# A hybrid stream step on eight cores: BG ahead of MIX, and a third unit begun in the first output step

## The chip, the cores and the metric

One Trainium2 chip, all 8 of its NeuronCores, one launch. Each core handles 136 of the 1088 tokens and reads all weights. The time is device microseconds of the slowest core; the median over several runs is given. The profiler shows one execution core by core.

## What is computed

One layer of a streaming encoder with two gated branches, then a last RMSNorm:

```python
h = rmsnorm(x, norm_g)
proj = jnp.einsum('btd,dc->btc', h, w_in)              # D_MODEL = 2048
xa, za, v, bg, cg, zb, ga, gb = jnp.split(proj, SPLIT_IDX, axis=-1)
# branch A: trailing mean over 2/4/8/16 frames minus the frame, a linear map per group of channels
ya, new_pool = pool_mixer(xa, pool_buf, offset, w_pool_mix, pool_scale)
ya = ya * jax.nn.silu(za)                              # width 1024
# branch B: depthwise causal convolution over 3 frames
yc, new_conv = conv_mixer(cg * v, conv_buf, w_conv)
yb = bg * yc * jax.nn.silu(zb)                         # width 1024
merged = (jax.nn.sigmoid(ga + b_gate[:D_MODEL]) * jnp.einsum('bte,ed->btd', ya, w_proj_pool)
          + jax.nn.sigmoid(gb + b_gate[D_MODEL:]) * jnp.einsum('bte,ed->btd', yb, w_proj_conv))
y = rmsnorm(x + jnp.einsum('btd,de->bte', merged, w_out), final_norm_g)
```

All inputs are float32, and the result keeps nearly that accuracy: every product of a weight is taken in two parts, as told below.

## The kernel before

Tokens lie along the free dimension, channels along the 128 partitions. A *unit* is the 1 MB of weights for 128 output columns (16 k tiles of 128 x 128). A *step* multiplies two units (line 64, `STEPS`): for each of 4 channel groups ZA, ZB, XA, CG, V, MIX, BG; then for each of 8 column pairs j the *triple* GA, GB, AB (two gates and both branch projections); then 8 output steps OUT. MIX is small: its weights are 256 KB and go to PE unsplit.

Each unit but those of MIX and of the first two steps goes through three engines. SP loads it into a place of a ring of 6 to 9 places (`raw`, two in `in_m`, one in `xg`; lines 138 to 150 work out which unit takes which place). ACT makes `hi`, the unit rounded to fp32r (`weights_hi`, L554), as soon as it has landed. DVE makes `lo = raw - hi` in bf16 (`weights_lo`, L719), which also frees the place: SP waits for `lo_made` of the unit that was there before (L329), or for `unit_done` where that one went to PE as it was (L331). There are 4 `hi` and 4 `lo` buffers.

PE does a step in two halves: 32 matmuls of `hi` against the operand's high and low part side by side (`by_hi`, L367), then 32 of `lo` against the operand in bf16 (`by_lo`, L372). Then ACT copies the low sums out of PSUM (`copy_low`, L568), DVE adds high and low sums (`sum_product`, L729, L732), and what belongs to the kind follows. Each product has one of 4 PSUM places in turn; PE waits until the product four before is summed (`wait_place`).

ACT and DVE run a list that is written out by rounds, one for each step `s` (lines 684 and 973). A round has the work after the step just done (`post_1`, `post_2`, `post_3` on DVE), the work left from the step before that (`late`), and the units to be split now (`units_ahead`: two steps ahead on ACT, one on DVE), interleaved in a fixed order. For the kinds of this change:

- V: sum, `u = cg * v` (L855 to L861). One round later ACT makes six scaled copies of `u`, the taps of the convolution (L633), and copies its tails; DVE adds the taps (`add_taps`, L900) as the last thing in that round.
- MIX: PE multiplies `diff`, which DVE made after XA (L772), by weights as loaded (L361); DVE multiplies by the gate (L847); one round later ACT makes the high part and DVE the low part for the branch projection (L573, L741).
- BG: sum, product with the convolution (L868), product with SiLU of zb (L882); one round later its high and low part.
- AB: two projections, gated and added (`merge`, L779); high and low part make the *merged pair* j, k tiles 2j and 2j + 1 of the output's operand `m_op`, `m_bf`. `m_op` lies where `in_m` was.
- OUT: DVE adds the residual (L905, L907), ACT squares and scales.

The first output step (`project_out`, L474) multiplies k tiles 0 to 13 of its two units, `hi` and then `lo`, then waits for the last merged pair and does tiles 14 and 15. ACT makes the `hi` of the third output unit ahead of that merged pair and that of the fourth behind it (`less` in `units_ahead`). The last output step works unit by unit (`project_last`, L499; L916 to L922 on DVE), then come the norm (L536 to L559, L929 to L933), scaling (L998) and four stores (L342).

Of the kernel before, what the change touches and what calls it, by code (L numbers as in the profile page):

```python
# [42 lines left out]
KD, KE = D // P, E // P  # L43
# [14 lines left out]
def hybrid_stream_step(nc, x_t, consts_in, w_in, w_mix, w_proj, w_out, y_t, pool_tails_out, conv_tails_out):  # L58
# [5 lines left out]
    STEPS = []  # L64
    for g in range(NG):
        STEPS += [("ZA", g), ("ZB", g), ("XA", g), ("CG", g), ("V", g), ("MIX", g), ("BG", g)]
# [85 lines left out]
    with ExitStack() as ctx:  # L152
# [147 lines left out]
        def parts_made(w):  # L300

            return PART[w] + 1

        COPIED = {p: n for n, p in enumerate(
# [12 lines left out]
        def _(sp):  # L317
# [5 lines left out]
            for w in range(len(FIRST_UNITS), NU):  # L323
# [3 lines left out]
                before = BEFORE[w]  # L327
                if before in PART:
                    sp.wait_ge(lo_made, parts_made(before))  # L329
                elif before is not None:  # L330
                    sp.wait_ge(unit_done, before + 1)  # L331
# [26 lines left out]
        def _(pe):  # L358
# [115 lines left out]
            def project_out(s, j):  # L474
                out = place("OUT", j)
                wait_place("OUT", j)

                for k0, k1 in ((0, KD - 2), (KD - 2, KD)) if j == 0 else ((0, KD),):
                    if j == 0:
                        pe.wait_ge(m_lo_made, k1 // 2)  # L480
                    for c, w in enumerate(UNITS_OF[s]):
                        pe.wait_ge(hi_made, parts_made(w))
                        for k in range(k0, k1):
                            m = by_hi(w, out[:, c, :], k, m_op[:, k, :, :], k == 0)
                        if k1 == KD:
                            m.then_inc(hi_used, 1)
                    if j == 0:
                        pe.wait_ge(m_bf_made, k1 // 2)
                    for c, w in enumerate(UNITS_OF[s]):
                        out_by_lo(w, out[:, c, :], k0, k1)  # L490
# [54 lines left out]
        def _(act):  # L545
# [29 lines left out]
            def merged_hi(i):  # L575
                c0 = 2 * i
                if i == 0:
                    act.wait_ge(lo_made, parts_made(LAST_IN[IN_M[0]]))
                if i == 3:
                    act.wait_ge(lo_made, parts_made(LAST_IN[IN_M[1]]))  # L580
# [3 lines left out]
            def post(kind, i):  # L584
# [28 lines left out]
                if kind == "OUT":  # L613
# [5 lines left out]
                    if i == 0:  # L619
                        act.wait_ge(lo_made, parts_made(LAST_IN[IN_XG]))  # L620
# [90 lines left out]
        def _(dve):  # L711
# [261 lines left out]
            for s in range(1, NS + 1):  # L973
# [9 lines left out]
                if before:  # L983
                    late(*before)
                post_2(*after)
# [3 lines left out]
                if before and before[0] == "V":  # L989
                    add_taps(before[1])  # L990
# [78 lines left out]
```

## Time and profile before

| what | value |
|---|---|
| median of 3 runs | 390.07 us (388.45 to 418.67) |
| the profiled execution | 388.31 us |
| its span on the slowest core (core 3) | 386.0 us, of 383.7 to 386.0 |
| PE, DVE, ACT busy on that core | 93%, 83%, 72% |
| DMA read, written | 119.89 MB, 1.25 MB |

The span runs from a core's first to its last instruction. Rows are from core 3 unless another is named. In rows of instructions, `out<-in` are the program's names, then come the count, the time, and in brackets the idle time ahead of it with what ended that. PE is the matmul engine, PEld its weight loads. PEclk is TensorE's granted clock as a share of full speed. L numbers are lines of the kernel.

### The profile page before, as it was taken

How to read it: one execution, taken by the hardware profiler on the slowest of the kernel's cores; microseconds unless marked ns; L12 is line 12 of the kernel's file. 1: busy time of each engine (PE TensorE's matmuls, PEld its weight loads, DVE VectorE, ACT ScalarE, POOL GpSimd, SP SyncE). 2: the span in 40 equal slices, each digit the busy share in tenths (PEclk: the TensorE clock that was granted, in tenths of full speed). 3: DMA queues.
4: the chain of work that ended last, by engine and by line, in shares of the span. 5: the costliest groups of instructions: out<-in, count | busy, mean ns of one | idle time of the engine just before them, and what ended most of it. 6: DMA issues, size and time to landing. Idle time of an engine off the chain costs nothing.

```text
span 386.0 us, 8497 instructions; the slowest of 8 cores (383.7 to 386.0 us)
## 1 busy us (share of the span) xinstructions
PE 358.6 (93%) x3644; PEld 351.2 (91%) x3644; DVE 318.7 (83%) x318; ACT 276.4 (72%) x327; POOL 5.6 (1%) x10
## 2 busy tenths in 40 slices
PE   3899889999999999969999999999989999899992
PEld 2799889999999999969999999998989998799992
DVE  2466598989898998799988887889798888999984
ACT  4168568876887687668887777687777768697841
POOL 4000000000000000000000000000000000000000
PEclk9999989999999999989999999999999999999997
DMA  7999999999999999999999999999999999999803
GB/s 200 332 326 340 314 335 343 333 340 336 344 342 321 335 341 317 336 340 342 344 342 338 331 339 324 340 332 335 342 335 334 339 332 312 301 330 325 304 2 115
DMA packets 18469, 121.68 MB, mean 315 GB/s; under 512 B 2304, under 2 KB 2688, under 8 KB 4096
## 3 DMA queue, kind: packets, MB, share of 16 engines
q1 hardware_dynamic: 18432, 121.15, 94.0%
q8 instruction: 28, 0.46, 0.4%
q14 instruction: 9, 0.07, 0.1%
HBM read 119.89 MB, written 1.25 MB: 314 GB/s over the span
## 4 chain that ended last, share of the span: by engine, by line
DMA 44%; PE 28%; DVE 15%; issue 7%; ACT 4%; SPq 1%; DVEq 0%; ACTq 0%
DMA raw<-w_in_dram 40%; PE ps L367 15%; DVE lo L719 10%; PE ps L372 8%; PE ps L361 5%; DMA raw<-w_out_dram 4%; ACT hi L554 1%; ACT low_sum L568 1%; DVE window L757 1%; DVE xg L998 1%; DVE za L729 0%; SPq L320 0%; DVE mixed L825 0%; ACT window L633 0%; PE ps L390 0%
## 5 line engine op out<-in xcount | busy, mean ns | idle before, releaser
L554 ACT ACTIVATE hi<-raw 128x2048 fp32r<-128x2048 f32 x82 | 156.6, 1914 | 59.8 <-DMA raw<-w_in_dram 42.4
L719 DVE TENSOR_TENSOR lo<-raw,hi 128x2048 bf16<-128x2048 f32 x82 | 186.3, 2284 | 4.2 <-ACT hi L554 4.2
L367 PE MATMUL ps<-x_op,hi 128*128 128x272 f32 (+2 forms) x1216 | 164.2, 292 | 0.0
L367 PEld LDWEIGHTS ps<-x_op,hi 128*128 128x128 f32 x1216 | 156.7, 188 | 0.0
L372 PE MATMUL ps<-x_bf,lo 128*128 128x136 bf16 (+2 forms) x1216 | 82.7, 226 | 10.1 <-DVE lo L719 10.1
L372 PEld LDWEIGHTS ps<-x_bf,lo 128*128 128x128 bf16 x1216 | 74.1, 99 | 14.4 <-DVE lo L719 12.0
L367 PE MATMUL ps<-m_op,hi 128*128 128x272 f32 x256 | 34.5, 291 | 1.7 <-DVE m_op L741 1.7
L367 PEld LDWEIGHTS ps<-m_op,hi 128*128 128x128 f32 x256 | 32.6, 188 | 1.9 <-DVE m_op L741 1.9
L719 DVE TENSOR_TENSOR lo<-in_m,hi 128x2048 bf16<-128x2048 f32 x14 | 32.0, 2284 | 2.4 <-ACT hi L554 2.4
L554 ACT ACTIVATE hi<-in_m 128x2048 fp32r<-128x2048 f32 x14 | 26.7, 1911 | 8.1 <-DMA in_m<-w_in_dram 7.3
L554 ACT ACTIVATE hi<-xg 128x2048 fp32r<-128x2048 f32 x12 | 22.9, 1912 | 10.3 <-DMA xg<-w_in_dram 8.7
L719 DVE TENSOR_TENSOR lo<-xg,hi 128x2048 bf16<-128x2048 f32 x12 | 27.4, 2284 | 0.0
L568 ACT ACTIVATE low_sum<-ps 128x272 f32<-128x272 f32 (+2 forms) x54 | 19.8, 381 | 0.7 <-PE ps L372 0.7
L367 PE MATMUL ps<-ya_op,hi 128*128 128x272 f32 x128 | 19.4, 293 | 0.0
L367 PE MATMUL ps<-yb_op,hi 128*128 128x272 f32 x128 | 18.7, 288 | 0.0
L361 PEld LDWEIGHTS ps<-xg,raw 128*128 128x128 f32 x128 | 16.3, 203 | 2.3 <-DMA raw<-w_in_dram 2.3
L361 PE MATMUL ps<-xg,raw 128*128 128x136 f32 x128 | 16.6, 294 | 1.9 <-DMA raw<-w_in_dram 1.9
L367 PEld LDWEIGHTS ps<-yb_op,hi 128*128 128x128 f32 x128 | 17.1, 188 | 0.0
L367 PEld LDWEIGHTS ps<-ya_op,hi 128*128 128x128 f32 x128 | 17.0, 188 | 0.0
L372 PE MATMUL ps<-m_bf,lo 128*128 128x136 bf16 x256 | 16.9, 223 | 0.0
L372 PEld LDWEIGHTS ps<-m_bf,lo 128*128 128x128 bf16 x256 | 15.1, 98 | 0.6
L729 DVE TENSOR_TENSOR za<-ps,low_sum 128x272 f32<-128x272 f32 x11 | 4.8, 439 | 11.8 <-ACT low_sum L568 11.7
(98 smaller groups left out, 217.6 us busy)
## 6 DMA issues: line engine op xcount, KB each, us to landing
raw<-w_in_dram SPq DMA_DIRECT2D x56, 1024.0 KB, 17.0
raw<-w_out_dram SPq DMA_DIRECT2D x16, 1024.0 KB, 11.6
raw<-w_proj_dram SPq DMA_DIRECT2D x14, 1024.0 KB, 14.1
in_m<-w_in_dram SPq DMA_DIRECT2D x13, 1024.0 KB, 19.2
xg<-w_in_dram SPq DMA_DIRECT2D x11, 1024.0 KB, 16.4
x<-x_t_dram SPq DMA_DIRECT2D x4, 304.0 KB, 5.2
raw<-w_mix_dram SPq DMA_DIRECT2D x4, 256.0 KB, 18.8
in_m<-w_proj_dram SPq DMA_DIRECT2D x1, 1024.0 KB, 16.5
```

Source lines behind the costliest of these rows:

```text
L361: return nc.tensor.matmul(out[:, 0:op.shape[1]], raw(n, k * P, (k + 1) * P), op, start=first, stop=last)
L367: return nc.tensor.matmul(out[:, 0:2 * w].rearrange("p (h n) -> p h n", h=2), hi[:, PART[n] % R_HI, k * P:(k + 1) * P], op, start=first, s ...
L372: return nc.tensor.matmul(out[:, 0:op.shape[1]], lo[:, PART[n] % R_LO, k * P:(k + 1) * P], op, start=first, stop=last)
L554: nc.scalar.activation(hi[:, n % R_HI, 0:cols], raw(w, 0, cols), ACT.Copy).then_inc(hi_made, 1)
L568: nc.scalar.activation(low_sum[:, n % 2, :, 0:w], ps[n % R_PS][:, :, w:2 * w], ACT.Copy) \
L719: nc.vector.tensor_tensor(lo[:, n % R_LO, 0:cols], raw(w, 0, cols), f32(hi[:, n % R_HI, 0:cols]), ALU.subtract).then_inc(lo_made, 1)
L729: nc.vector.tensor_tensor(dst, high, low, ALU.add).then_inc(product_summed, 1)
L757: nc.vector.tensor_tensor(dst[:, :, m:XE_N], src[:, :, m:XE_N], src[:, :, m - half:XE_N - half], ALU.add).then_inc(window_step, 1)
L998: nc.vector.tensor_tensor(own, own, r, ALU.mult).then_inc(y_made, 1)
```

## The change

In each group BG comes ahead of MIX, so PE, SP's loads, the PSUM places and the rounds of ACT and DVE follow that order. DVE's `add_taps` moves from the end of its round to a place ahead of `post_2`, since BG's product now falls into that round and needs the taps. A place of the ring whose last unit was one of MIX is waited for by `unit_done` wherever that can now occur (`place_free`).

In the first output step PE takes k tiles 0 to 13 of a third unit, the first one of the next output step, in `hi`, ahead of its wait for the last merged pair. The next output step then does only tiles 14 and 15 of that unit's `hi`.

```diff
-        STEPS += [("ZA", g), ("ZB", g), ("XA", g), ("CG", g), ("V", g), ("MIX", g), ("BG", g)]
+        STEPS += [("ZA", g), ("ZB", g), ("XA", g), ("CG", g), ("V", g), ("BG", g), ("MIX", g)]
...
+        def place_free(w):
+
+            return (lo_made, parts_made(w)) if w in PART else (unit_done, w + 1)
...
-                before = BEFORE[w]
-                if before in PART:
-                    sp.wait_ge(lo_made, parts_made(before))
-                elif before is not None:
-                    sp.wait_ge(unit_done, before + 1)
+                if BEFORE[w] is not None:
+                    sp.wait_ge(*place_free(BEFORE[w]))
...
             def project_out(s, j):
-                out = place("OUT", j)
-                wait_place("OUT", j)
-
-                for k0, k1 in ((0, KD - 2), (KD - 2, KD)) if j == 0 else ((0, KD),):
-                    if j == 0:
-                        pe.wait_ge(m_lo_made, k1 // 2)
-                    for c, w in enumerate(UNITS_OF[s]):
-                        pe.wait_ge(hi_made, parts_made(w))
-                        for k in range(k0, k1):
-                            m = by_hi(w, out[:, c, :], k, m_op[:, k, :, :], k == 0)
-                        if k1 == KD:
-                            m.then_inc(hi_used, 1)
-                    if j == 0:
-                        pe.wait_ge(m_bf_made, k1 // 2)
-                    for c, w in enumerate(UNITS_OF[s]):
-                        out_by_lo(w, out[:, c, :], k0, k1)
+                K = KD - 2
+                (w0, w1), out = UNITS_OF[s], place("OUT", j)
+                if j == 0:
+                    w2, out_next = UNITS_OF[s + 1][0], place("OUT", 1)
+                    wait_place("OUT", 0)
+                    pe.wait_ge(m_lo_made, K // 2)
+                    out_by_hi(w0, out[:, 0, :], 0, K)
+                    out_by_hi(w1, out[:, 1, :], 0, K)
+                    pe.wait_ge(m_bf_made, K // 2)
+                    out_by_lo(w0, out[:, 0, :], 0, K)
+                    out_by_lo(w1, out[:, 1, :], 0, K)
+                    wait_place("OUT", 1)
+                    out_by_hi(w2, out_next[:, 0, :], 0, K)
+                    pe.wait_ge(m_lo_made, KD // 2)
+                    out_by_hi(w0, out[:, 0, :], K, KD)
+                    out_by_hi(w1, out[:, 1, :], K, KD)
+                    pe.wait_ge(m_bf_made, KD // 2)
+                    out_by_lo(w0, out[:, 0, :], K, KD)
+                    out_by_lo(w1, out[:, 1, :], K, KD)
+                else:
+                    if j > 1:
+                        wait_place("OUT", j)
+                    out_by_hi(w0, out[:, 0, :], K if j == 1 else 0, KD)
+                    out_by_hi(w1, out[:, 1, :], 0, KD)
+                    out_by_lo(w0, out[:, 0, :], 0, KD)
+                    out_by_lo(w1, out[:, 1, :], 0, KD)
+
+            def out_by_hi(w, out, k0, k1):
+                pe.wait_ge(hi_made, parts_made(w))
+                for k in range(k0, k1):
+                    m = by_hi(w, out, k, m_op[:, k, :, :], k == 0)
+                if k1 == KD:
+                    m.then_inc(hi_used, 1)
...
                 if before:
                     late(*before)
+                    if before[0] == "V":
+                        add_taps(before[1])
                 post_2(*after)
                 for w in units[1:]:
                     weights_lo(w)
                 post_3(*after)
-                if before and before[0] == "V":
-                    add_taps(before[1])
```

Left out of the diff: three more waits that take `place_free` (lines 578, 580 and 620).

## Rows read from the trace of the kernel before

**Rows 1.** Page: DMA's 40 slices, and a load's issue (count, KB, us to landing)
```profile
DMA  7999999999999999999999999999999999999803
...
raw<-w_in_dram SPq DMA_DIRECT2D x56, 1024.0 KB, 17.0
```

**Rows 2.** Waits: engine and line, releaser, us in total, times, longest
```profile
ACT hi L554 <- DMA raw<-w_in_dram: 42.4, 43, 2.2
...
PE ps L372 <- DVE lo L719: 10.8, 11, 2.1
...
PE ps L367 <- DVE m_op L741: 1.7, 1, 1.7
```

**Rows 3.** Stretches: PE, PEld, DVE, ACT, POOL busy (x count), PEclk, DMA share, GB/s
```profile
70.00:110.00 40.00, 40.00 (x430) 39.53 (x429) 35.88 (x40) 30.26 (x38) 0.00 (x0) 1.00 1.00 339
...
240.00:325.00 85.00, 81.00 (x854) 79.23 (x853) 73.66 (x63) 63.98 (x73) 0.00 (x0) 1.00 0.99 335
```

**Rows 4.** PE's waits between 235 and 325 us, all of them
```profile
PE ps L372 <- DVE lo L719: 4.0, 5, 1.3
```

**Rows 5.** Timeline of the first output steps: PE, ACT, DVE
```profile
334.77 0.77 PE L367 MATMUL ps<-m_op,hi 128*128 128x272 f32 x4 [1.72 <-DVE m_op L741]
...
335.60 4.27 PE L367 MATMUL ps<-m_op,hi 128*128 128x272 f32 x32
339.71 2.07 PE L372 MATMUL ps<-m_bf,lo 128*128 128x136 bf16 x32
341.59 1.13 PE L367 MATMUL ps<-m_op,hi 128*128 128x272 f32 x7
...
334.46 5.50 ACT L554 ACTIVATE hi<-raw 128x2048 fp32r<-128x2048 f32 x3
...
334.63 4.49 DVE L719 TENSOR_TENSOR lo<-raw,hi 128x2048 bf16<-128x2048 f32 x2
```

**Rows 6.** Timeline, core 3: DVE's last residual sum
```profile
377.71 0.30 DVE L922 TENSOR_TENSOR ya<-ps,ya 128x136 f32<-128x136 f32 x1 [0.40 <-PE ps L372]
```

**Rows 7.** Timeline, core 5: DVE's last residual sum
```profile
377.24 0.30 DVE L922 TENSOR_TENSOR ya<-ps,ya 128x136 f32<-128x136 f32 x1
```

**Rows 8.** Waits of SP's queue for a unit used unsplit
```profile
SPq L335 <- PE ps L361: 10.4, 4, 3.4
```

**Rows 9.** Timeline of the second group's end: PE, ACT, DVE
```profile
91.05 1.14 PE L361 MATMUL ps<-diff,raw 128*128 128x136 f32 x8
...
107.97 2.08 PE L372 MATMUL ps<-x_bf,lo 128*128 128x136 bf16 x32
...
97.17 1.92 ACT L554 ACTIVATE hi<-raw 128x2048 fp32r<-128x2048 f32 x1 [1.77 <-DMA raw<-w_in_dram]
98.98 0.40 ACT L633 ACTIVATE conv<-u,consts 128x138 f32<-128x138 f32 x1
...
100.97 0.92 DVE L900 TENSOR_TENSOR conv<-conv,window 128x276 f32<-128x276 f32 x2
...
106.17 0.50 DVE L868 TENSOR_TENSOR bg<-bg,conv 128x144 f32<-128x144 f32 x2
106.59 2.28 DVE L719 TENSOR_TENSOR lo<-raw,hi 128x2048 bf16<-128x2048 f32 x1
108.79 0.43 DVE L882 TENSOR_TENSOR bg<-bg,zb_silu 128x272 f32<-128x272 f32 x1
```

**Rows 10.** Waits of PE on core 6 for a branch's last low part
```profile
PE ps L367 <- DVE yb_op L741: 2.3, 1, 2.3
```

**Rows 11.** Cores: span and mean granted clock
```profile
core 5: 385.4 us, clock 0.981
```

**Rows 12.** Clock: PE behind a wait, a stretch as in 3, and core 0's output stage
```profile
51.08 2.02 PE L372 MATMUL ps<-x_bf,lo 128*128 128x138 bf16 x16 [1.07 <-DVE lo L719]
...
50.00:60.00 10.00, 8.93 (x83) 8.87 (x83) 9.04 (x10) 6.86 (x5) 0.00 (x0) 0.83 1.00 338
...
334.17 5.79 PE L367 MATMUL ps<-m_op,hi 128*128 128x272 f32 x32
```

More of the change, by code:

```diff
@@ L577, in merged_hi @@
                 if i == 0:
-                    act.wait_ge(lo_made, parts_made(LAST_IN[IN_M[0]]))
+                    act.wait_ge(*place_free(LAST_IN[IN_M[0]]))
                 if i == 3:
-                    act.wait_ge(lo_made, parts_made(LAST_IN[IN_M[1]]))
+                    act.wait_ge(*place_free(LAST_IN[IN_M[1]]))
                 operand_hi(m_op[:, c0:c0 + 2, 0, :], branch[0][:, :, :], merged, i + 1, m_hi_made)
@@ L619, in post @@
                     if i == 0:
-                        act.wait_ge(lo_made, parts_made(LAST_IN[IN_XG]))
+                        act.wait_ge(*place_free(LAST_IN[IN_XG]))
                     for c in range(2):
```

## The prediction, made before the change was run

> **What bounds the kernel now.** I began with the page: PE is busy over nine tenths of the span, and the sixteen DMA engines show a 9 in every slice from the second to the 37th [rows 1]. Either could be the bound, so the busy shares alone don't decide. The list of waits does: ACT, which makes the rounded `hi` copy of each weight unit, stands idle in front of it because the unit has not landed, 42.4 us in 43 waits for that one kind of load alone, while PE loses 10.8 us in 11 waits for the remainder `lo` and 1.7 us in one wait for the last merged pair [rows 2]. So units are taken up as they land, and PE runs a little behind them. The table by stage says where each limit holds: from 70 to 110 us, where the groups run, PE is busy all 40 us and the DMA share is 1.00; from 240 to 325 us, where gates and branch projections run, the DMA share is 0.99 at 335 GB/s and PE is idle 4 us of 85 [rows 3]. All 4.0 us of that are waits for `lo`, five of them [rows 4].
>
> PE takes 341.59 - 335.60 = 5.99 us for a step of two units, 32 `hi` and 32 `lo` matmuls [rows 5], so 18.0 us for a triple GA, GB, AB. Its six units are 6 x 1.0486 = 6.29 MB, which at 335 GB/s take 18.8 us. So in each of the eight triples PE could catch up 0.8 us, 6.4 us in all, and what it doesn't need to catch up shows as the 4.0 us of waits. My reading: the loads set when PE reaches the output stage; PE's own lateness inside the groups is forgiven up to about 4 us. In the output stage the last load has landed by some 367 us (the 39th slice is empty), and core 3's end hangs on PE: its last residual sum waits 0.40 us for a matmul [rows 6]. Core 5's end does not: its last sum waits for nothing, it stands behind DVE's own work on the last units [rows 7].
>
> A load takes 17.0 us from issue to landing [rows 1] and 1.0486 MB at 335 GB/s take 3.1 us, so about five lie in the queue. A place that is freed 3 us later leaves the queue full.
>
> **The swap of BG and MIX.** What does it remove? Behind its start PE has the two kinds of wait of [rows 2] and no other, none of them for MIX's operand or weights, so nothing on PE's path. What does it add? No instruction and no byte; it is a new order on every queue, and I walk it through the group around 91 to 111 us [rows 9].
>
> PE: MIX began at 91.05 and took 0.9; now BG takes that place. BG is a step of two units, 6.0 us, so it ends at 97.0, MIX at 97.9, and the next group begins when it did. SP: the places after MIX are now freed by MIX's end, one step later; this wait is there today, 10.4 us in 4 times [rows 8], and what stands behind it on SP are the next loads, covered by five loads in the queue. If that cover were gone it would cost at most the mean of one such wait, 2.6 us, per group.
>
> ACT: its copy of BG's low sums now stands behind the `hi` of 97.17 (1.92, to 99.1) and takes 0.4, to 99.5. Then comes the next unit's `hi`, which lands 3.1 after the one at 97.17, 100.3 to 102.2, and only then the six products of the taps, 2.0 us long (from 98.98 to 100.97 today, when DVE adds them): 102.2 to 104.2. DVE: sum of BG to 99.9, one `lo` of 2.24 (4.49 for two [rows 5]) to 102.1, and now the new wait: the two adds of the taps are moved ahead of BG's product, since that product needs them in the same round. 2.1 us idle, adds 0.92 to 105.1, two products 0.50 and 0.43 to 106.0. Queued behind that wait: the `lo` of the following ZB step's first unit (2.24), BG's remainder and MIX's product (of the size of the one at 108.79, 0.4 each), and the `lo` of ZB's second unit (2.24), done at 111.3. Today that one runs from 106.59 to 108.9. PE asks for it half way through ZB's `lo` matmuls, at 107.97 + 0.94 = 108.9: it now waits about 2.3 us where it waits for nothing today.
>
> Does each of the four groups pay it? In the walk the late chain hangs on landings (97.17, then 3.1 later), and these don't move. Once PE is 2.3 us late, it comes to the next group's ZB 2.3 us later and the `lo` is there. So I take 2.3 us of lateness once, and the merge stage forgives it: 4.0 us of waits become 1.7. Contribution at the end: 0. The bounds: below, nothing is gained, as the arrival at the output stage is set by landings; above, four times 2.3 less 4.0, or +5.2 us.
>
> On core 6 PE has one wait more, 2.3 us for the low part of BG's last product ahead of the first AB [rows 10]. In the new order MIX's last product takes that place in ACT's and DVE's lists, so that wait changes its name and not its size.
>
> Here a rule speaks against me. The stage from 70 to 110 us has weight loads on PE 39.53 of 40 us and 339 GB/s [rows 3]. The Trainium skill, "Perfetto Trace Analysis", section "Identifying the Most-Contended Engine", judges TensorE by the busy share of its weight loads and DMA by the share of HBM's peak, which it puts at 358 GB/s a core. By it the stage is PE's, 99% against 95%, and the stage of 240 to 325 us is a draw, 93% against 94%. By that rule 2.3 us lost on PE are lost. I weigh the trace's waits higher: ACT's waits for landings run through the groups too.
>
> **The output stage.** Today PE does 14 k tiles of the first two units (28 `hi`, 28 `lo`), then stands 1.72 us until the last pair's low part is made, at 334.77 [rows 5]. The new code puts 14 `hi` matmuls of the third unit there. A `hi` takes (339.71 - 335.60) / 32 = 0.128 us and a `lo` (341.59 - 339.71) / 32 = 0.059, so that is 14 x 0.128 = 1.79 us. That unit's `hi` is made before (it is the one that ACT makes ahead of the merged pair) and its PSUM place held the last GB product, whose sum DVE makes ahead of the first two units' `lo`. So PE is back at 334.84, does the rest of the first step (0.83) and the third unit's two last tiles (0.26) by 335.93. What is late next? The fourth unit's `hi`: ACT makes three in a row from 334.46, 5.50 together, so the first is there at 336.4. PE waits 0.45, does 16 tiles to 338.4 and 32 `lo` to 340.3; the `lo` it needs at 339.4 is made at 334.63 + 4.49 = 339.1. Today it gets there at 341.59. The gain is 1.3 us, of the 1.72 that the gap was worth (the upper bound); the lower is 0, where loads or DVE hold the end. Every later step has its units earlier than PE asks for them, and core 3's end moves with PE: 386.0 - 1.3 = 384.7.
>
> But the time is that of the slowest core. Core 5, at 385.4 today [rows 11], gains nothing, since its last sum stands behind DVE. So the slowest core goes from 386.0 to about 385.4: the sum is 0 - 0.6 = -0.6 us. The profiled execution took 388.31 us, 2.3 more than its span. Forecast 385.4 + 2.3 = 387.7 us. The median of the runs shown, 390.07, is 1.8 above that execution; the sum stands against the execution.
>
> **Rivals.** *PE is the bound after all:* the 2.3 us stay and the 1.3 are won: 388.3 + 1.0 = 389.3. For it: PE is busy 40 of 40 us in the groups. Against it: the five waits after 240 us, which a bound engine would not have. 15%. (It is what the rule above would make of the swap.)
>
> *Nothing moves.* Some core is always held by its last loads or by DVE, and with landings as they fall in another execution the slowest is not below 386.0: 388.3. For it: core 5. 20%.
>
> *Slower: the tap chain is paid in every group.* The place is DVE's new wait for the taps; it decides from the point where DVE's forced idle time exceeds its slack, which is 40 - 35.88 = 4.1 us in 40 [rows 3]. I count 2.1 for the taps and at most 1.4 for BG's sum, so it stays below, narrowly. Then 4 x 2.3 - 4.0 - 0.6 = +4.6: 392.9. 10%.
>
> *Slower, and by the clock.* After the waits near 50 us the 16 matmuls at 51.08 take 2.02 us where 32 take 2.08 at 107.97, and the granted clock of 50 to 60 us is 0.83 [rows 9, 12]. Between 1.2 and 2.4 GHz a mean of 0.83 is 3.4 us at the lower, or 1.7 us lost. Were each group's wait followed by that: 4 x (2.3 + 1.7) - 4.0 - 0.6 = +11.4: 399.7. Against it: core 3's gap of 1.72 us is followed by no slower matmul (4.27 us for the 32 at 335.60). 4%. (The Trainium skill, "TensorE: Matmul & The Clock Gate", Part 1, has the throttled clock as the default that activity releases; it would side with this rival.)
>
> *Faster than forecast.* On core 0 the same gap is followed by 32 matmuls in 5.79 us against core 3's 4.27 [rows 12]: without the gap 1.5 us more go there. Where such a stretch holds the slowest core of an execution and DVE's chain none, 1.3 + 1.5 = 2.8 us are won: 385.5. 6%.
>
> **How the numbers follow.** Forecast 45%, its own range 386.6 to 388.3 (the bounds of the output stage's gain). The whole range, 385.5 to 391.6, reaches down to the last rival and up to the groups' 2.3 us paid twice with nothing forgiven and 1.3 won (388.3 + 3.3); it leaves out the two slow rivals. Two per cent, about what a measurement of this kernel can tell from no change, are 7.8 us: only the clock's case is beyond it on one side (4%), and on the other I know of no 7.8 us to be had while the loads fill the time to 366 us (2%). Within: 94%.
>
> **What would show it.** Right: PE's wait for the merged pair is gone and a shorter one for the fourth unit's `hi` stands in its place; a DVE wait for the taps and a PE wait for a ZB `lo` in the groups; fewer `lo` waits after 240 us; DMA share and the last landing as before. Wrong: waits of PE in all four groups with a lower granted clock behind them, gaps in the DMA share, or a last landing that moves by more than 1 us.

## The result, and the profile after

The changed kernel takes 386.28 us, the median of 6 runs (385.69 to 387.03); in the same comparison the kernel before takes 389.33 us (6 runs, 388.45 to 418.67). The ratio is 0.9932, with a 95% interval of 0.9908 to 0.9956: about 2.6 us faster, and within 2%. The forecast was 387.7 us in a range of 385.5 to 391.6. Executions far above the others of their kernel, such as that of 418.67 us, are left out of every comparison here.

The profiled execution after takes 386.54 us. Its span on the slowest core, now core 0, is 384.5 us, and the eight cores lie between 382.3 and 384.5 us, against 383.7 to 386.0 before. All cores ran at a granted clock of 0.981 to 0.993, as they did in the profiled execution of before. That turned out to matter: in the later runs, on three chips, most cores ran at about 0.917, and on the one of these chips on which the changed kernel itself was run again it is the slower one (0.5%, below).

Waits of core 0 after, the first line of the list and those that the text speaks of (engine and line, releaser, us in total, times, longest); they answer to [rows 2]:

```profile
ACT hi L574 <- DMA raw<-w_in_dram: 36.7, 36, 3.5
...
PE ps L373 <- DVE lo L739: 8.4, 8, 1.8
...
DVE conv L920 <- ACT window L653: 7.9, 4, 2.1
...
PE ps L368 <- issue: 1.9, 1, 1.9
...
PE ps L368 <- ACT hi L574: 0.7, 2, 0.4
```

PE's wait for the last merged pair is gone. In its place stands the wait for the `hi` of the fourth output unit, 0.32 us (next but two). New are DVE's four waits for the taps, one in each group, and 1.9 us of PE ahead of the first branch projections.

The second group on core 0 after, ACT, DVE and PE (start, duration, engine and line, operation, tiles, count, idle time before and what ended it); it answers to [rows 9]:

```profile
99.31 0.38 ACT L588 ACTIVATE low_sum<-ps 128x272 f32<-128x272 f32 x1
...
102.50 0.39 ACT L653 ACTIVATE conv<-u,consts 128x138 f32<-128x138 f32 x1
...
104.43 0.93 DVE L920 TENSOR_TENSOR conv<-conv,window 128x276 f32<-128x276 f32 x2 [2.00 <-ACT window L653]
...
109.27 2.28 DVE L739 TENSOR_TENSOR lo<-raw,hi 128x2048 bf16<-128x2048 f32 x1
109.54 1.12 PE L373 MATMUL ps<-x_bf,lo 128*128 128x136 bf16 x16
...
111.61 1.12 PE L373 MATMUL ps<-x_bf,lo 128*128 128x136 bf16 x16 [0.95 <-DVE lo L739]
```

This is the forecast chain to within 0.3 us: low sums at 99.3 (forecast 99.1), taps done and added from 104.43 (104.2), the second `lo` of ZB done at 111.55 (111.3). PE's wait behind it is 0.95 us, not 2.3, because PE on this core asks for that `lo` only at 110.66 (108.9 in the forecast).

The step into the first projections: on core 0 after PE, and ahead of it the DVE instruction that it waits for; then PE on core 3 before; then two stretches of core 0 after (PE, PEld, DVE, ACT, POOL busy, PEclk, DMA share, GB/s):

```profile
192.18 0.43 DVE L761 TENSOR_TENSOR ya_op<-ya,ya_op 128x272 fp32r<-128x272 f32 x1
...
192.83 1.74 PE L368 MATMUL ps<-ya_op,hi 128*128 128x272 f32 x8 [1.93 <-issue]
...
194.36 2.01 PE L368 MATMUL ps<-yb_op,hi 128*128 128x272 f32 x8
...
196.18 1.44 PE L368 MATMUL ps<-ya_op,hi 128*128 128x272 f32 x8
```

```profile
191.27 1.25 PE L367 MATMUL ps<-ya_op,hi 128*128 128x272 f32 x8
192.37 1.17 PE L367 MATMUL ps<-yb_op,hi 128*128 128x272 f32 x8
193.38 1.17 PE L367 MATMUL ps<-ya_op,hi 128*128 128x272 f32 x8
```

```profile
192.00:198.00 6.00, 5.17 (x29) 5.20 (x30) 6.00 (x6) 3.97 (x5) 0.00 (x0) 0.72 0.99 344
...
240.00:325.00 85.00, 85.00 (x916) 83.91 (x914) 73.96 (x63) 64.77 (x73) 0.00 (x0) 1.00 1.00 334
```

The low part of MIX's last product ends at 192.6, and PE starts on it at 192.83. Behind that wait the rows of 24 matmuls add up to 1.74 + 2.01 + 1.44 = 5.19 us where they are 3.59 before, at a granted clock of 0.72, between the levels of 1.2 and 2.4 GHz. Rows overlap a little: from start to start all 32 `hi` matmuls of these first projections take 5.64 us, against 4.1. The same happens on five of the eight cores (5.5 to 5.6 us; 4.1 on the other three), where before it happened on one (core 6). Wait and slow matmuls are forgiven: from 240 to 325 us PE on core 0 now runs without a pause, where it lost 4.1 us before and core 3 4.0 [rows 3, 4]. Over the eight cores these waits are now 0 to 2.7 us, 1.1 in the mean, against 0.7 to 4.1 and 2.9 before. The DMA share is 1.00 (0.99 on core 3 before).

The output stage on core 0 after; it answers to [rows 5]:

```profile
331.27 2.62 PE L368 MATMUL ps<-m_op,hi 128*128 128x272 f32 x18
...
332.63 0.44 DVE L761 TENSOR_TENSOR m_op<-za,m_op 128x272 fp32r<-128x272 f32 x1 [0.50 <-ACT m_op L593]
332.82 5.60 ACT L574 ACTIVATE hi<-raw 128x2048 fp32r<-128x2048 f32 x3
...
334.78 2.26 PE L368 MATMUL ps<-m_op,hi 128*128 128x272 f32 x16 [0.32 <-ACT hi L574]
```

The 18 matmuls are the third unit's 14 and four of the first two units: no pause between them. The fourth unit's `hi` comes 0.32 us late.

The end: start of the last load's `hi` and the last residual sum, core 0 after, core 5 after, then core 0 and core 5 before (core 5's last sum before is [rows 7]):

```profile
367.00 1.91 ACT L574 ACTIVATE hi<-raw 128x2048 fp32r<-128x2048 f32 x1 [0.22 <-DMA raw<-w_out_dram]
...
376.31 0.30 DVE L942 TENSOR_TENSOR ya<-ps,ya 128x136 f32<-128x136 f32 x1
```

```profile
366.33 1.92 ACT L574 ACTIVATE hi<-raw 128x2048 fp32r<-128x2048 f32 x1 [0.38 <-DMA raw<-w_out_dram]
...
375.50 0.30 DVE L942 TENSOR_TENSOR ya<-ps,ya 128x136 f32<-128x136 f32 x1 [0.27 <-PE ps L373]
```

```profile
367.01 1.92 ACT L554 ACTIVATE hi<-raw 128x2048 fp32r<-128x2048 f32 x1 [0.48 <-DMA raw<-w_out_dram]
...
377.81 0.30 DVE L922 TENSOR_TENSOR ya<-ps,ya 128x136 f32<-128x136 f32 x1 [0.40 <-PE ps L372]
```

```profile
368.19 1.91 ACT L554 ACTIVATE hi<-raw 128x2048 fp32r<-128x2048 f32 x1 [0.26 <-DMA raw<-w_out_dram]
```

Core 0's last load is where it was, and its last sum comes 1.50 us earlier, no longer behind PE. Core 5 has the same 9.1 us from last `hi` to last sum as before (377.24 - 368.19 = 9.05; 375.50 - 366.33 = 9.17), but its last load is up 1.86 us earlier, and its last sum now waits 0.27 us for PE.

### The profile page after: what moved, and what is told of

Read it like the earlier page. It is cut to its first block, busy times and chain, and to the rows that moved or that the text cites. A ratio compares the mean times of both kernels' runs of the same rounds, so it can differ in the third digit from the quotient of the medians.

```text
span 384.5 us, 8497 instructions; the slowest of 8 cores (382.3 to 384.5 us)
## 1 busy us (share of the span) xinstructions
PE 357.7 (93%) x3644; PEld 349.6 (91%) x3644; DVE 319.0 (83%) x318; ACT 275.9 (72%) x327; POOL 5.7 (1%) x10
## 3 DMA queue, kind: packets, MB, share of 16 engines
HBM read 119.89 MB, written 1.25 MB: 315 GB/s over the span
## 4 chain that ended last, share of the span: by engine, by line
DMA 32%; PE 32%; DVE 19%; issue 9%; ACT 6%; SPq 2%; DVEq 0%; ACTq 0%
PE ps L368 22%; DMA in_m<-w_in_dram 16%; DVE lo L739 13%; DMA raw<-w_in_dram 12%; PE ps L373 10%; DMA raw<-w_out_dram 4%; ACT hi L574 2%; ACT window L653 1%; DVE conv L920 1%; ACT conv L653 1%; SPq L336 1%; DVE window L777 1%; DVE xg L1018 1%; DVE yb_op L761 0%; SPq L324 0%
## 5 line engine op out<-in xcount | busy, mean ns | idle before, releaser
L574 ACT ACTIVATE hi<-raw 128x2048 fp32r<-128x2048 f32 x84 | 160.3, 1911 | 61.2 <-DMA raw<-w_in_dram 36.7
L739 DVE TENSOR_TENSOR lo<-raw,hi 128x2048 bf16<-128x2048 f32 x84 | 190.5, 2282 | 5.3 <-ACT hi L574 5.3
L373 PE MATMUL ps<-x_bf,lo 128*128 128x136 bf16 (+2 forms) x1216 | 80.7, 224 | 8.6 <-DVE lo L739 8.4
L373 PEld LDWEIGHTS ps<-x_bf,lo 128*128 128x128 bf16 x1216 | 72.8, 98 | 12.5 <-DVE lo L739 10.3
L574 ACT ACTIVATE hi<-in_m 128x2048 fp32r<-128x2048 f32 x12 | 22.9, 1912 | 10.9 <-DMA in_m<-w_in_dram 7.8
L739 DVE TENSOR_TENSOR lo<-in_m,hi 128x2048 bf16<-128x2048 f32 x12 | 27.4, 2282 | 2.1 <-ACT hi L574 2.0
L368 PE MATMUL ps<-yb_op,hi 128*128 128x272 f32 x128 | 19.5, 297 | 0.0
L368 PEld LDWEIGHTS ps<-yb_op,hi 128*128 128x128 f32 x128 | 18.0, 197 | 0.0
```

The lines of the kernel that those rows point to most:

```text
L368: return nc.tensor.matmul(out[:, 0:2 * w].rearrange("p (h n) -> p h n", h=2), hi[:, PART[n] % R_HI, k * P:(k + 1) * P], op, start=first, s ...
L373: return nc.tensor.matmul(out[:, 0:op.shape[1]], lo[:, PART[n] % R_LO, k * P:(k + 1) * P], op, start=first, stop=last)
L574: nc.scalar.activation(hi[:, n % R_HI, 0:cols], raw(w, 0, cols), ACT.Copy).then_inc(hi_made, 1)
L739: nc.vector.tensor_tensor(lo[:, n % R_LO, 0:cols], raw(w, 0, cols), f32(hi[:, n % R_HI, 0:cols]), ALU.subtract).then_inc(lo_made, 1)
```

## The experiments

Theory A is the forecast: landings set when PE arrives at the output stage, lateness of PE is forgiven, and the output part brings about 1.3 us. Theory B: the swap itself brings something. Theory C: PE is the bound, and what it loses is lost. Theory D: the output part brings all. The granted clock differed between cores, so the cores are told apart by it; the table gives the mean span in us, and the number of core executions in it. The ratio in the last column is of whole executions, whose slowest core ran nearly always at 0.917.

| kernel | cores at 0.97 or more | against before | cores at 0.91 to 0.93 | against before | ratio of times, 95% interval |
|---|---|---|---|---|---|
| before, on these chips | 384.75 (38) | | 388.01 (602) | | |
| swap alone | 384.79 (16) | 0.0 | 389.95 (32) | +1.9 | 1.0061, 1.0041 to 1.0080 |
| output part alone, both runs | 383.55 (28) | -1.2 | 388.05 (156) | 0.0 | 1.0008, 0.9995 to 1.0020; 0.9995, 0.9977 to 1.0014 |
| the change, again | 381.95 (2) | -2.8 | 389.61 (38) | +1.6 | 1.0052, 1.0031 to 1.0073 |
| the change, taps first | 383.11 (18) | -1.6 | 388.65 (30) | +0.6 | none |
| the change, early operands, both runs | 382.52 (4) | -2.2 | 388.60 (172) | +0.6 | 1.0020, 1.0007 to 1.0034; 1.0018, 1.0001 to 1.0034 |
| the same, and MIX's low part first | 382.85 (2) | -1.9 | 387.98 (94) | 0.0 | 1.0000, 0.9991 to 1.0010 |
| before, last MIX five times | 385.02 (8) | +0.3 | 391.91 (32) | +3.9 | 1.0098, 1.0077 to 1.0119 |
| the change, last MIX five times | none | | 392.08 (32) | +4.1 | 1.0117, 1.0099 to 1.0134 |
| before, half of GA loaded, both runs | 377.25 (2) | -7.5 | 388.00 (166) | 0.0 | 0.9999, 0.9987 to 1.0010; 1.0002, 0.9987 to 1.0018 |

A core at 0.97 or more was here one of two or four in its execution, beside others at 0.917; whether that eases its loads was not tried. In the change's own result (the six runs at the top) the 48 core executions, all at 0.97 or more, have a mean of 383.40: 1.35 below the 384.75 of before.

The row of before pools three chips, whose means at 0.97 or more are 384.93 (24), 383.32 (6) and 385.28 (8), with single cores from 382.0 to 387.5. So a figure that rests on two cores is loose by a us or more: against before on its own chip the change again is -1.4, not -2.8. On the chip with 24 the swap alone is -0.1, the output part alone -1.4 (26 cores), taps first -1.8, and the last MIX five times +0.1.

A second table, from the timelines of the profiled executions: mean over the cores of one clock of the start of the first projection (the first matmul by `ya_op`), of PE's wait ahead of it, of the start of the output stage (the first by `m_op`), and of the span.

| kernel, granted clock | cores | first projection | wait | output stage | span | span less output stage |
|---|---|---|---|---|---|---|
| before, 0.98 | 8 | 191.06 | 1.30 | 326.43 | 385.10 | 58.67 |
| the change, 0.98 | 8 | 191.97 | 1.94 | 325.88 | 383.16 | 57.28 |
| swap alone, 0.98 | 4 | 192.43 | 1.94 | 326.23 | 384.95 | 58.72 |
| output part alone, 0.99 | 4 | 190.57 | 0.72 | 326.73 | 383.90 | 57.17 |
| before, last MIX five times, 0.99 | 4 | 192.85 | 0 | 327.06 | 385.27 | 58.21 |
| output part alone (second run), 0.917 | 8 | 200.41 | 0 | 331.84 | 388.14 | 56.30 |
| the change again, 0.917 | 8 | 201.27 | 1.46 | 332.68 | 389.11 | 56.43 |
| swap alone, 0.917 | 4 | 202.53 | 1.45 | 333.95 | 390.43 | 56.48 |
| MIX's low part first, 0.917 | 8 | 199.97 | 0 | 331.39 | 387.68 | 56.29 |
| before, last MIX five times, 0.917 | 4 | 203.81 | 0 | 335.24 | 391.77 | 56.53 |
| the change, taps first, 0.917 | 4 | 200.36 | 0.47 | 331.77 | 388.10 | 56.33 |
| before, half of GA loaded, 0.917 | 8 | 199.81 | 0 | 331.24 | 387.61 | 56.37 |

**The parts apart.** Swap alone is the changed kernel with `project_out` of before; output part alone is the kernel before with the new `project_out` and `out_by_hi`, and the order of groups as it was:

```diff
-        STEPS += [("ZA", g), ("ZB", g), ("XA", g), ("CG", g), ("V", g), ("BG", g), ("MIX", g)]
+        STEPS += [("ZA", g), ("ZB", g), ("XA", g), ("CG", g), ("V", g), ("MIX", g), ("BG", g)]
```

> BG ahead of MIX with the taps added earlier on DVE, the output stage as before. Theory A (the loads set when PE reaches the output stage, and its lateness in the groups is forgiven): the time of the kernel before, within 0.5 us; DVE waits for the taps some 2 us in each group, PE waits 0.5 to 2 us for the lo of ZB, and its waits for lo after 240 us fall from 4.0 to under 2.5 us. Theory B (the swap itself brings the part of the gain that the forecast lacks): 0.8 to 1.5 us faster than before, with the output stage reached earlier. Theory C (PE is the bound): 1 to 3 us slower than before.

> The new first output step alone, groups in the old order. Theory A: 0.6 to 1.3 us faster than before, PE's wait for the last merged pair replaced by one of 0.3 to 0.5 us for the fourth unit's hi, 4 us of waits for lo after 240 us as before. Theory B: the same here, so 0.6 to 1.3 us, and the rest of the 2.5 us in the run of the swap alone. Theory D (all of the gain is the output stage's, since every core's end, the loads' last landing too, moves with it): 2.0 to 2.8 us faster than before.

At a clock of 0.97 or more Theory A holds: the swap gives 0.0, its four cores reach the output stage at 326.23 against 326.43, and the output part gives 1.2 in the span and 58.67 - 57.17 = 1.5 us of the time from the output stage on. B falls there. The 2.0 us or more that Theory D expected of the output part did not come; but the change's own cores are only 1.35 below before, and of that the output part has nearly all. As expected, PE's waits for `lo` between 240 and 325 us fall with the swap alone, to 0 to 1.6 us on the four cores. PE comes to the first projections 1.4 us late (192.43 against 191.06), on three of the four cores with slow matmuls behind (5.6 to 6.5 us for the 32 `hi` that otherwise take 4.1), and none of that is left at the output stage. At 0.917 the swap costs 1.9 us and the output part brings nothing. With the swap alone, core 5, at 0.982, still has the gap (its list of waits, first fence), while core 0, at 0.915, has no wait of PE at all behind 325 us. With the output part alone, second run, this is the output stage of core 0 at 0.918 (DVE's and PE's timeline, the other two fences):

```profile
PE ps L368 <- DVE m_op L742: 1.8, 1, 1.8
```

```profile
334.12 0.44 DVE L760 TENSOR_TENSOR m_op<-za,m_op 128x272 fp32r<-128x272 f32 x1 [0.50 <-ACT m_op L592]
```

```profile
334.48 1.83 PE L372 MATMUL ps<-m_bf,lo 128*128 128x136 bf16 x28
336.12 2.50 PE L367 MATMUL ps<-m_op,hi 128*128 128x272 f32 x18
```

There the pair is made at 334.56 and PE ends its first 56 matmuls at 336.1: it comes later than the pair, and there is no gap to fill. The run was repeated:

> The change's output part alone, once more. Theory A, cores at 0.97 or more: 1.3 us shorter than the kernel before, by the gap of 1.7 us less what the fourth hi costs. Theory D (the output part brings the whole gain of the change): 2.0 us or more. Theory C, cores at 0.917: 0, since PE comes late to the output stage there and has no gap.

It gave the same on 78 more core executions at 0.917, and 383.65 on two at 0.99.

**The taps ahead of the `hi`.**

```diff
+                if before and before[0] == "V":
+                    late(*before)
                 for w in units[:1]:
                     weights_hi(w)
-                if before:
+                if before and before[0] != "V":
                     late(*before)
```

> The changed kernel with ACT's taps made ahead of that round's first weight unit, so that DVE does not wait for them. Theory A: DVE's four waits for the taps of 2 us each shrink below 0.5 us, PE's waits for ZB's lo in the groups fall under 0.5 us, its waits for lo after 240 us grow by what was saved, and the time is the changed kernel's within 0.5 us. Theory C (PE is the bound): 1 to 2.5 us faster than the changed kernel.

DVE's waits for the taps are gone from the list of core 5, PE's waits for `lo` between 240 and 325 us are back at 2.2 to 3.4 us on the four cores at 0.99, as expected, and the mean span at 0.97 or more is 383.11, level with the change's 383.40, though on another chip: lateness in the groups costs nothing there, as Theory A has it. At 0.917 it is 1.0 us shorter than the change, the low end of the 1 to 2.5 expected of Theory C, and PE's wait ahead of the first projections is 0.47 us, not 1.46.

**PE made late on purpose.** The last group's MIX is multiplied five times:

```diff
-                for c in range(2):
+                for r in range(5 if i == NG - 1 else 1):
+                    for c in range(2):
...
```

> The kernel before with MIX of the last group multiplied five times instead of once: some 3.6 us more of PE work just ahead of the gates, result unchanged. Theory A (4.0 us of PE's lateness are forgiven by the loads): the waits for lo after 240 us fall from 4 to about 0.5 us and the time rises by 0 to 0.6 us. Theory C (PE is the bound): the time rises by 3 to 3.6 us.

At 0.917 PE is 3.8 us late at the first projection, against the cores at 0.917 that have no wait there (about 200.0), and still 3.7 us late at the output stage (331.5); the span pays 3.9. At 0.99 the lateness is 1.8 us at the first projection, since a wait of 1.30 is filled, 0.6 at the output stage, and 0.3 in the span. PE's waits on core 5 from 240 to 345 us, at 0.994:

```profile
PE ps L372 <- DVE lo L720: 1.6, 2, 1.3
PE ps L367 <- DVE m_op L742: 1.4, 1, 1.4
```

On that core before, the first of these was 3.1 us in 5 waits. From 240 to 325 us the other three cores at 0.99 have 1.0, 2.9 and 2.8 us left, so the expected fall from 4 to 0.5 us is not there. That the lateness is forgiven between the first projections and the output stage is shown by the second table; that the waits for `lo` are what shrinks by it is shown with the swap alone, not here.

**The change once more, and late as well.**

> The changed kernel itself, beside the kernel before on the same chip, with the cores told apart by their granted clock. Theory A (the landings set the end, PE's lateness is forgiven) holds for cores that run at a mean granted clock of 0.97 or more: there the changed kernel is 1.4 to 2.0 us shorter than the kernel before. Theory C (PE is the bound, what it waits is paid) holds for cores at about 0.917, whose groups run at 0.81: there the swap's 2.4 us are paid and the output stage's gap was not there to be filled, so 2.0 to 2.6 us longer. If A held everywhere: shorter by the same on all cores. If C held everywhere: longer by 0.5 to 1 us on all cores.

> The changed kernel with the last group's MIX multiplied five times (64 matmuls more, about 3.6 us of PE's time; the product is the last of the five). The changed kernel has at most 0.9 us of PE's waits left between 240 and 325 us. Theory A in its plain form (the merge stage forgives up to its waits): 2.7 us or more later at the output stage, and 2 to 3.6 us longer on all cores. Theory A with the last output step, where PE waits 5 us for lo, as a second place that forgives: 0 to 1 us longer on cores at 0.97 or more. Theory C, on cores at 0.917: 3.6 to 4 us longer.

The second has the same edit as above, on the changed kernel. Both ran on a chip whose cores were nearly all at 0.917, and the change is slower there, 1.0052 in time and 1.6 us in the span, short of the 2.0 to 2.6 expected. Multiplying MIX five times adds 2.5 us to it and not 3.6 to 4: the 1.46 us wait ahead of the first projections is filled by it. The case that would have told how much the changed kernel still forgives at a higher clock did not come up. Two expectations, here and below, speak of 5 us of waits for `lo` in the last output step. That was a misreading: those waits are at the sums of squares of x at the start, and the list of PE's waits behind 325 us on core 3 has none for `lo`. From the changed kernel on this chip: stretches of core 3 (columns as above), the page's row of PEclk, and two of core 3's waits:

```profile
70.00:110.00 40.00, 40.00 (x371) 39.61 (x370) 33.12 (x37) 28.37 (x37) 0.00 (x0) 0.81 1.00 334
110.00:235.00 125.00, 123.53 (x1204) 122.22 (x1202) 108.31 (x109) 91.83 (x108) 0.00 (x0) 0.89 0.97 324
240.00:325.00 85.00, 85.00 (x910) 84.14 (x909) 77.92 (x67) 67.36 (x74) 0.00 (x0) 1.00 1.00 337
```

```profile
PEclk9988888888888888888999999999999999999998
```

```profile
ACT hi L574 <- PE ps L368: 18.1, 10, 2.0
...
ACT hi L574 <- DMA raw<-w_in_dram: 14.1, 13, 2.5
```

From the third slice to the nineteenth, through the groups, the granted clock is 0.8, and PE is busy without a break; in the merge stage it is 1.00 again. PE comes to the first projections 9.3 us later than at 0.98 (201.27 against 191.97 in the mean), and ACT now waits for PE (18.1 us) more than for loads from `w_in` (14.1 in 13 waits; the changed kernel at 0.991 had 36.7 in 36).

**Half of the GA loads.**

```diff
+                if any(w in UNITS_OF[STEP["GA", j]] for j in range(NJ)):
+                    cols, source = cols // 2, source[:, 0:cols // 2]
                 sp.dma_start(raw(w, 0, cols), source).then_inc(raw_landed[SLOT[w]], 16)
```

> The kernel before with only half of each GA unit loaded (16 half units, 8.4 MB less; the other half of the multiplied weights is what the place held before, so GA's gates are not the reference's); every engine's instructions are the same. Theory A: PE's 4.0 us of lo waits after 240 us and its 5 us of lo waits in the last output step go, 6 to 9 us shorter on cores at 0.97 or more, down to PE's own work. Theory C: PE sets the end, 0 to 1 us shorter there; on cores at 0.917 only the last step's waits can go, 3 to 6 us.

> The kernel before with half of each GA unit left unloaded, once more, for cores at a granted clock of 0.97 or more (none were seen in the first look, where all cores ran at 0.917 and nothing moved). Theory A (landings set the end on such cores): PE's lo waits after 240 us (4.0 us) and in the last output step (5 us) go or shrink, 3 to 9 us shorter there. Theory C (PE is the bound everywhere): 0 to 1 us. On cores at 0.917 both: 0.

8.4 MB less to read, 7% of all, and at 0.917 the time does not move: 0.9999 and 1.0002. The 3 to 6 us that were expected there rested on the misreading named above. One execution of the second run had two cores at 0.985 and 0.995, with spans of 377.4 and 377.1, 7.5 us below before; the other six, at 0.916 to 0.919, stood at 387.2 to 389.3. The page's read total is 111.50 MB against 119.89. In the stage of 240 to 325 us, core 3 at 0.917:

```profile
240.00:325.00 85.00, 85.00 (x923) 84.12 (x920) 77.23 (x68) 67.65 (x77) 0.00 (x0) 1.00 0.97 291
```

PE is as busy with 291 GB/s as with 337. At 0.917 PE is the bound; at 0.98 and more the loads are. The latter rests on two cores of one execution, beside the runs above.

**Operands earlier.** The change, with taps and MIX's operand ahead of that round's `hi` on ACT, and the fourth output unit's `hi` ahead of the last merged pair:

```diff
+                early = before and before[0] in ("V", "MIX")
+                if early:
+                    late(*before)
                 for w in units[:1]:
                     weights_hi(w)
-                if before:
+                if before and not early:
                     late(*before)
...
+                    if after == ("AB", NJ - 1):
+                        weights_hi(units.pop(0))
                     if after[0] in ("AB", "OUT"):
                         post(*after)
```

> The changed kernel with three things moved in ACT's list: the taps and MIX's operand are made ahead of that round's first hi, and the fourth output unit's hi ahead of the last merged pair. Both theories: DVE's waits for the taps and PE's 1.9 us ahead of the first projections are gone or under 0.5 us, and PE's 0.32 us for the fourth unit's hi too. Theory A: on cores at a granted clock of 0.97 or more no more than 0.3 us of change against the changed kernel, since what goes was forgiven. Theory C: on cores at 0.917 the 1.4 us of the wait ahead of the projections and up to 1 us of waits in the groups come back, so 1.5 to 2.4 us shorter than the changed kernel, level with the kernel before. Rival: the hi copies that are now made later delay the lo behind them, and PE waits as long for those: no change on either.

> The changed kernel with the taps, MIX's operand and the fourth output unit's hi made earlier, once more. Theory A, cores at 0.97 or more: level with the changed kernel, which is 1.4 to 2.0 us shorter than the kernel before; so 1.4 to 2.3 us shorter than before. Theory C, cores at 0.917: 0.6 to 0.8 us longer than before, as in its first look (388.5 against 387.9).

And with MIX's low part ahead of the sum and the `lo` of its round on DVE too:

```diff
+                early = before and before[0] == "MIX"
+                if early:
+                    late(*before)
                 post_1(*after)
```

> The changed kernel with the taps, MIX's operand and the fourth output unit's hi made earlier on ACT, and with MIX's low part also made ahead of the sum and the lo of its round on DVE. If the 0.5 us that PE still waits ahead of the first projections is DVE's place in the list, it goes. Theory C, cores at 0.917: 0 to 0.2 us longer than the kernel before there, against 0.6 to 0.8 us with the low part left where it was. Theory A, cores at 0.97 or more: 1.4 to 2.3 us shorter than before, as the changed kernel. If the whole chip runs at 0.97 or more, a ratio of 0.991 to 0.996. Rival: the sum that now stands behind that low part delays the copy or the product that PE's place waits for, and the 0.5 us come back elsewhere.

The first projection on core 3 at 0.917 in the change again, with the taps first alone, with early operands, and with MIX's low part first:

```profile
202.06 1.24 PE L368 MATMUL ps<-ya_op,hi 128*128 128x272 f32 x8 [1.47 <-issue]
```

```profile
199.80 1.24 PE L368 MATMUL ps<-ya_op,hi 128*128 128x272 f32 x8 [0.47 <-issue]
```

```profile
200.01 1.24 PE L368 MATMUL ps<-ya_op,hi 128*128 128x272 f32 x8 [0.46 <-issue]
```

```profile
199.25 1.25 PE L368 MATMUL ps<-ya_op,hi 128*128 128x272 f32 x8
```

The taps alone take 1.0 us out of the wait; MIX's operand and the fourth `hi` made earlier on ACT take out no more, and the 1.0 us won against the change is less than the 1.5 to 2.4 expected; MIX's low part first takes out the remainder. The span follows: 389.61, 388.65, 388.60, 387.98, the last level with before (ratio 1.000). On the two cores at 0.99 in the profile of the early operands the wait for the fourth `hi` is gone too, but ahead of the first projections 0.47 and 1.21 us are left, the latter for a `hi`, which is near to what the rival had. So the cost of the swap at 0.917 is, as far as the spans resolve it, the wait for MIX's last operand and the taps' chain ahead of it. This last version was never behind either kernel: at 0.917 level with before and 1.6 us ahead of the change; at 0.97 or more 1.9 us ahead of before, though on two cores alone. The output part alone, with the groups in the old order, does about as well (0.0 and -1.2).

## Why the prediction was right, and where not

- **Loads set the arrival; lateness is forgiven.** Right at the granted clock for which it was worked out: 326.43 before, 326.23 with the swap alone, after a start of the first projections that was 1.4 us later (0.9 in the change), not 2.3. Extra PE work of some 3.7 us added 0.3 to the span. The rival that PE is the bound, put at 15%, is what happens on cores at 0.917: the swap is paid, 1.6 to 1.9 us, and the loads have no effect. The rival's own sum missed one thing, which makes it the worse: it counted the 1.3 us of the gap as won, and a PE that comes late finds no gap.
- **The rule weighed there.** The Trainium skill, "Perfetto Trace Analysis", section "Identifying the Most-Contended Engine", would compare 39.61 of 40 us of weight loads with 334 GB/s in the groups at 0.917, and names PE: the runs agree. At 0.98 the same stage had 39.53 of 40 us and 339 GB/s [rows 3], from which it names PE too; but there what PE lost in the groups was not lost at the end, though by the rule, as the prediction applied it, it would have been. What the profiles show different between the two is whom ACT waits for.
- **The taps.** DVE's wait was sized right (2.1 forecast, 2.0 measured), and so was the time of the late `lo` (111.3, 111.55). PE's wait behind it was mis-sized and misplaced: not 2.3 us once, but 1.78, 0.95, 0.60 and 0.45 us in the four groups of core 0. The prediction named waits in all four groups, with a lower clock behind them, as a sign of being wrong; the waits came on five of the eight cores, the lower clock did not (0.98 to 1.00 from 30 to 190 us). Other waits of PE shrank: summed from 30 us to the first projection it waits 6.8 us in the mean of the cores, against 6.3 before. Since this is forgiven, the sum didn't feel it.
- **"That wait changes its name and not its size."** Half right. Before, the wait ahead of the first projections was 2.3 us on core 6 [rows 10] and 0 on core 3, 1.30 in the mean of the cores; after, it is 1.94 on all of them. At 0.917 it goes from 0 to 1.46 us, and that is most of what the change costs there.
- **The output stage.** Gain 1.3 forecast; 58.67 - 57.28 = 1.4 measured, and 1.5 with this part alone. The wait for the fourth `hi` was 0.32, not 0.45.
- **"Core 5 gains nothing."** This is the step that failed in the sum. It took core 5's last landing as fixed, and with it the slowest core's span at 385.4. That landing came 1.86 us earlier, more than the 1 us that the prediction had named as a sign of being wrong, and core 5 ended at 383.5. What was right in kind is the chain: core 5's last sum stands 9.1 us behind the start of the last `hi`, before and after. But it is no longer DVE's alone, as after the change it waits 0.27 us for PE. Over the eight cores the start of the last `hi` went from 367.0 to 366.0, and with the gap filled every core stands 8.65 to 9.31 us behind it (9.05 to 10.80 before). That splits the 1.94 us that the mean span lost between the two profiled executions into 1.0 of earlier landings, 0.8 of a shorter way from them to the last sum, and 0.15 behind that; it is a sum of times and does not say what caused them. By the second table it is 0.55 of earlier arrival at the output stage and 1.39 in it. Earlier landings alone bring nothing: with the swap alone the last `hi` starts at 366.2 too, the span is 0.15 below before, and the last sum on all four cores waits for PE. Why the landings came earlier is open: besides those 366.2, the output part alone had 366.6 on its four cores at 0.99, too few to tell an effect from one execution's chance.
- **The size.** The measured 386.28 lies in the whole range, but 0.3 below the forecast's own range of 386.6 to 388.3. Forecast -0.6 us against the profiled 388.31. The six runs after have a mean of 386.26, or 2.05 less: the slowest core's span went from 386.0 to a mean of 384.4 (1.6), and what lies around the span from 2.3 to 1.9 (0.4). The remainder to the measured 2.6 is that the profiled execution was below the other runs of before, which average 388.9 in the comparison. One of those four, 390.07, is 1.5 us above the other three, and its cores' clocks are not on record; without it the mean is 388.5 and the change 2.25 us. The gain of the output stage that the sum had worked out, 1.3, is thus about right; letting core 5 hold the end is what cut it to 0.6.
- **The clock.** Theory of 4%: a wait in every group with slow matmuls behind it. Not in the groups; but ahead of the first projections, behind waits of 1.9 us, slow matmuls came on five of the eight cores, where one had them before. They cost about 1.5 us each (5.5 to 5.6 us for the 32 `hi`, against 4.1), and that was forgiven. The rival "faster", that filling the gap spares core 0 its slow matmuls as well, was right for PE: the last `hi` matmuls on core 0 start 2.74 us earlier (374.49 to 371.75) against 2.8 forecast, of which 1.50 reached the end, since DVE's chain behind the last load came next. Core 0 was the only one of the eight with slow matmuls behind that gap, so this is not where the mean gain comes from.

## What to carry to other kernels

Ask of each stage not which engine is busiest but who waits for whom: here ACT waiting for landings, against ACT waiting for PE, went with which of two equally busy resources was the bound. Try the parts of a change apart: here the output part brought the gain at the higher clock and cost nothing at the lower, and the swap brought nothing at the higher and cost 1.6 to 1.9 us at the lower. A kernel balanced within a few per cent between loads and matmuls changes its bound with the granted clock, so a change that costs PE waits and gains elsewhere can be a gain at one clock and a loss at another; look at the clock row of every run, and prefer the edit that costs nothing at either. If the end of a core hangs on a late landing, a gain on PE reaches it only as far as that chain allows; the slowest core's landing in one execution is no floor for the next kernel's.

## What was not expected of the hardware

On three chips most cores showed a mean granted clock of 0.917, from stretches at 0.81 and 0.89 in the groups and 1.00 later, with PE busy 40 of 40 us in the first. 0.81 is neither of the two levels of 1.2 and 2.4 GHz nor a short mix around a wait, since PE had none there. The Trainium skill, "TensorE: Matmul & The Clock Gate", Part 1, states a current limit that holds a die at 13/16 of the clock, or 81.2%; the 0.81 agrees. It speaks of the whole die, and in that the runs differ: one execution of the kernel with half the GA loads had two cores of a die at 0.985 and 0.995 and the other two at 0.919. And all eight cores of the profiled executions before and after did the same work at 0.981 or more. What decides between the two was not found.

At 0.917 the time from the first output matmul to the end was 56.3 to 56.5 us in six kernels, with either form of the output stage. A stage at whose start PE is already late has no gaps to fill.
